# Second feed-forward matrix in seven block products per pair of slabs

**Profile.** One profiled execution on the slowest core, in us unless ns is written; L12 is line 12 of the kernel. 1 busy time (PEld: TensorE's weight loads), 2 busy tenths in 40 slices (PEclk: granted clock), 3 DMA queues, 4 the chain that ended last, 5 costly groups with the idle time before them and its releaser, 6 DMA issues.

```text
span 1786.2 us, 23488 instructions
## 1 busy us (share of the span) xinstructions
PE 1760.0 (99%) x8784; PEld 1424.1 (80%) x8784; DVE 1220.5 (68%) x1786; ACT 711.5 (40%) x965; POOL 164.9 (9%) x40
## 2 busy tenths in 40 slices
PE   8999999999999999999999999999999999999998
PEld 8896888888888987788888888788656878888886
DVE  6368786877878456868877877864787545555556
ACT  5323442332434423452432333546785532222222
POOL 0000000000000000000000000000102244444442
PEclk9999999999999999999999999999999999999999
DMA  7330434333333242234333333263300222222221
GB/s 271 119 118 24 142 118 141 117 117 141 117 119 116 95 129 84 71 106 142 117 121 137 117 130 128 87 178 142 71 13 1 95 82 99 99 98 94 94 94 71
DMA packets 31727, 194.62 MB, mean 109 GB/s; under 512 B 5680, under 2 KB 6064, under 8 KB 9520
## 3 DMA queue, kind: packets, MB, share of 16 engines
q1 hardware_dynamic: 23184, 156.77, 25.0%
q10 hardware_dynamic: 8480, 36.97, 6.4%
HBM read 186.91 MB, written 2.11 MB: 106 GB/s over the span
## 4 chain that ended last, share of the span: by engine, by line
PE 91%; DVE 3%; issue 2%; ACT 1%; DMA 1%; POOL 0%; SPq 0%; DVEq 0%; ACTq 0%; PEldq 0%
PE ps L491 29%; PE ps L493 28%; PE ps L492 28%; PE ps L640 1%; PE ps L654 1%; DVE pb L2250 1%; DMA raw<-in_weights 1%; DMA x<-in_xin 0%; PE ps L662 0%; PE ps L912 0%; PE ps L827 0%; DVE wl L1733 0%; PE ps L562 0%; DVE nt L1701 0%; POOL wl L464 0%
## 5 line engine op out<-in xcount | busy, mean ns | idle before, releaser
L491 PE MATMUL ps<-xh,wh 128*128 128x512 f32 x1440 | 566.8, 394 | 6.2 <-DVE xl L1692 2.5
L493 PE MATMUL ps<-xh,wl 128*128 128x512 f32 x1440 | 561.0, 390 | 0.0
L492 PE MATMUL ps<-xl,wh 128*128 128x512 f32 x1440 | 560.5, 389 | 0.0
L1069 ACT ACTIVATE wh<-raw 128x2048 fp32r<-128x2048 f32 x143 | 273.6, 1915 | 455.9 <-DMA raw<-in_weights 451.4
L491 PEld LDWEIGHTS ps<-xh,wh 128*128 128x128 f32 x1440 | 270.3, 188 | 66.2 <-issue 4.9
L493 PEld LDWEIGHTS ps<-xh,wl 128*128 128x128 f32 x1440 | 270.3, 188 | 56.9
L492 PEld LDWEIGHTS ps<-xl,wh 128*128 128x128 f32 x1440 | 270.4, 188 | 56.4 <-issue 1.4
L1733 DVE TENSOR_TENSOR wl<-raw,wh 128x2048 fp32r<-128x2048 f32 x109 | 249.1, 2286 | 92.1 <-ACT wh L1069 92.0
L464 POOL TENSOR_TENSOR wl<-raw,wh 128x2048 fp32r<-128x2048 f32 x35 | 161.2, 4607 | 1593.3 <-ACT wh L1069 1494.1
L2339 DVE TENSOR_TENSOR ymix<-ymix,ps 128x512 f32<-128x512 f32 x112 | 74.3, 682 | 149.5 <-PE ps L493 144.8
L491 PE MATMUL ps<-wh,ah 128*128 128x512 f32 x432 | 170.9, 396 | 1.6 <-DVE yt L1974 1.6
(11 more groups left out here) (298 smaller groups left out, 2182.7 us busy)
## 6 DMA issues: line engine op xcount, KB each, us to landing
raw<-in_weights SPq DMA_DIRECT2D x144, 1024.0 KB, 4.8
adab<-in_ada ACTq DMA_DIRECT2D x22, 1024.0 KB, 4.8
t<-in_cst ACTq DMA_DIRECT2D x1, 3200.0 KB, 10.2
turned<-q ACTq DMA_DIRECT2D x8, 256.0 KB, 4.2
turned<-k ACTq DMA_DIRECT2D x8, 256.0 KB, 4.2
adab_tail<-in_ada ACTq DMA_DIRECT2D x2, 1024.0 KB, 9.6
out_y<-x SPq DMA_DIRECT2D x8, 256.0 KB, 2.0
x<-in_xin SPq DMA_DIRECT2D x3, 512.0 KB, 8.4
```

Source lines behind the costliest of these rows:

```text
L491: pe.matmul(out, w_hi, m_hi, start=start, stop=False)
L492: pe.matmul(out, w_hi, m_lo, start=False, stop=False)
L493: return pe.matmul(out, w_lo, m_hi, start=False, stop=stop)
L1069: act.activation(wh[:, s, :], raw[:, s, :], ACT.Copy).then_inc(hi_made, 1)
```

**Timings so far.**

| what | value |
|---|---|
| time, median of 3 | 1787.2 us |
| profiled execution, own time | 1788.01 us |
| its span in the trace | 1786.2 us |
| PE busy over the span | 1760.0 us (99%) |
| DVE busy over the span | 1220.5 us (68%) |
| from 1500 to 1700 us: PE / DVE / ACT / POOL busy of 200 us | 200.0 / 104.1 / 53.6 / 84.3 us |
| from 1760 us to the end, 26 us: PE / DVE busy | 20.19 / 17.90 us |
| PE waits after 1385 us that a semaphore explains | 2.6 us in all |
| DMA of one slab of 1024 KB, issue to landing, median | 4.8 us |
| ACT, high part of one slab, 128x2048 | 1.92 us |

**Task.**

```python
D_FF_2 = 4 * D_MODEL
...
        h = modulate(rms_norm_2(x, pre_norm_mlp[l]), sh2, sc2)
        y = jnp.square(jax.nn.relu(h @ w_ff1[l])) @ w_ff2[l]
        x = x + (1.0 + g2[:, None, :]) * rms_norm_2(y, post_norm_mlp[l])
```

**Change tried.** The hidden columns of two groups (512) and the 512 tokens are each cut into two blocks of 256, and the output columns into two of 512. For the first seven pairs of groups the second matrix is applied in seven block products on sums and differences of blocks, in place of eight block products on the blocks (`down2_step`, 12 matmuls each). VectorE makes four sums of the activation (`sum_a`) and four of the weights (`sum_w`); ScalarE and VectorE make the high and low parts of all seven operands on either side. Six of the seven products are added by VectorE into accumulators of their own (`add_step`), the seventh stays in two PSUM banks over all pairs. After the seventh pair the accumulators are joined into the outputs (`join`, 14 additions), and the last pair is done by plain products (`last_down2`). The low parts of the slabs move from GpSimd to VectorE (`low_up`), and the blocks of the second matrix come 2 MB at a time. GpSimd's clearing of `ymix` is gone.

```diff
+UPS = NG2 + 2
+FOURS = NG2 // 2
+BLOCKS2 = FF0 + UPS
+STEPS = 7
+STEP_BANKS = (2, 4, 2, 4, 2, 6, 4)
+ADDED = (0, 1, 2, 3, 4, None, 5)
+LOW_ORDER = (0, 3, 1, 2, 4, 5, 6)
+SUM_STEPS = (0, 1, 2, 4)
+W_SLOTS = 4
+ADDS = 12 * (FOURS - 1)
+JOINS = 14
...
+        w2h = at("w2h", [P, W_SLOTS, 2, S], F32R, arena)
+        w2s = at("w2s", [P, W_SLOTS, 2, S], F32, arena + 16384)
+        w2l = at("w2l", [P, W_SLOTS, 2, S], F32R, arena + 16384)
+        acc = at("acc", [P, 6, 2, S], F32, arena + 32768)
+        a2h = at("a2h", [P, STEPS, 2, GRP], F32R, arena + 57344)
+        a2s = at("a2s", [P, STEPS, 2, GRP], F32, arena + 71680)
+        a2l = at("a2l", [P, STEPS, 2, GRP], F32R, arena + 71680)
+        h2 = at("h2", [P, 3, 2, S], F32, arena + 86016)
+        fin = at("fin", [P, KT, S], F32, arena)
+        both = at("both", [P, 2, RING * SLABW], F32, wh_at)
+        raw2 = both[:, :, (RING - 1) * SLABW:RING * SLABW]
...
                 for s in range(RING):
                     load(i * RING + s, s)
-            for n in range(SLABS // RING * RING, SLABS):
-                load(n, n % RING)
+
+            def load_up(f):
+
+                sp.wait_ge(slab_used, (FF0 + f - (2 if f >= 3 else 3)) + 1 + RING)
+                sp.dma_start(raw[:, up_slot(f), :], weights[FF0 + f, :, :]).then_inc(raw_loaded[up_slot(f)], 16)
+
+            def load_blocks(four):
+
+                if four == 0:
+                    sp.wait_ge(slab_used, FF0 + 1 + RING)
+                else:
+                    sp.wait_ge(w_split, STEPS * four)
+                n = BLOCKS2 + 2 * four
+                sp.dma_start(raw2, weights[n:n + 2, :, :].rearrange("a p c -> p a c")).then_inc(raw_loaded[RING - 1], 16)
+
+            load_up(1)
+            load_up(2)
+            load_blocks(0)
+            load_up(3)
+            for four in range(1, FOURS):
+                load_up(2 * four + 2)
+                load_up(2 * four + 3)
+                if four < FOURS - 1:
+                    load_blocks(four)
...
-            pool.memset(ymix[:, :, :], 0.0).then_inc(zeroed, 1)
             low(FF0, FF0 % RING)
...
+            def up2(f):
+
+                n, s = FF0 + f, up_slot(f)
+                if f == 0:
+                    slab_fm(n, s, 0, fresh=(nl_ready, 5 * KT), half=half_done)
+                else:
+                    pe.wait_ge(rl_ready, 2 * f - 1)
+                    slab_fm(n, s, 0, half=half_done, ready=(slab_split, OWN + f), ms=(0,))
+                    pe.wait_ge(rl_ready, 2 * f)
+                    slab_fm(n, s, 0, ready=(slab_split, OWN + f), ms=(1,))
+
+            def down2_step(four, q):
+
+                pe.wait_ge(a_split, STEPS * four + LOW_ORDER.index(q) + 1)
+                pe.wait_ge(w_split, STEPS * four + q + 1)
+                s = w_slot(four, q)
+                for p in range(2):
+                    if q >= 2 and q < 5:
+                        pe.wait_ge(y2_added, 12 * four + 2 * ADDED[q - 2] + p + 1)
+                    elif q == 6:
+                        pe.wait_ge(y2_added, 12 * four + 2 * ADDED[3] + p + 1)
+                    elif q < 2 and four:
+                        pe.wait_ge(y2_added, 12 * (four - 1) + 2 * ADDED[(4, 6)[q]] + p + 1)
+                    for g in range(2):
+                        t = slice(p * P, (p + 1) * P)
+                        a = place(four, g)
+                        fresh = g == 0 and (q != 5 or four == 0)
+                        last = product(bank(STEP_BANKS[q] + p), a2h[:, q, a, t], a2l[:, q, a, t], w2h[:, s, g, :], w2l[:, s, g, :],
+                                       fresh, g == 1 and (q != 5 or four == FOURS - 2))
+                    last.then_inc(down2_done, 1)
+
+            def last_down2(o):
                 i, f = divmod(o, 2)
...
+                n = NG2 + f
+                s = up_slot(n)
+                b = (2, 3, 4, 5, 0, 1, 2, 3)[o]
+                if o < 2:
+                    pe.wait_ge(y2_added, ADDS - 4 + o + 1)
+                elif o < 4:
+                    pe.wait_ge(y2_added, ADDS - 2 + o - 2 + 1)
+                elif o < 6:
+                    pe.wait_ge(rl_ready, 2 * NG2 - 1 + o - 4)
+                else:
+                    pe.wait_ge(y2_added, ADDS + JOINS + o - 6 + 1)
+                for g in range(2):
+                    for r in range(2):
+                        kb = 2 * g + r
+                        w = slice(kb * S, (kb + 1) * S)
+                        t = slice(i % 2 * P, (i % 2 + 1) * P)
+                        a = place(FOURS - 1, g)
+                        last = product(bank(b), a2h[:, 2 * r + i // 2, a, t], a2l[:, 2 * r + i // 2, a, t],
+                                       wh[:, s, w], wl[:, s, w], kb == 0, kb == 3)
+                last.then_inc(down2_done, 1)
             pe.wait_ge(nt_odd, 5)
...
+            for f in range(4):
+                up2(f)
+            for four in range(FOURS - 1):
+                if four:
+                    up2(2 * four + 2)
+                    up2(2 * four + 3)
+                for st in range(STEPS):
+                    down2_step(four, st)
+            pe.wait_ge(a_split, STEPS * (FOURS - 1) + 4)
+            pe.wait_ge(slab_split, OWN + NG2)
+            for o in range(KT):
+                if o == 1:
+                    pe.wait_ge(slab_split, OWN + NG2 + 1)
+                last_down2(o)
...
+            def rectify(f, r):
+
+                four, g = divmod(f, 2)
+                if r == 0:
+                    act.wait_ge(half_done, LAYERS * W_OUT + 1 + f + 1)
+                else:
+                    used(FF0 + f)
+                if four >= 2 - g:
+                    act.wait_ge(a_split, STEPS * (four - 1 + g))
+                h = h2[:, h_buffer(f), r, :]
+                act.activation(h, bank(r), ACT.Relu).then_inc(rl_ready, 1)
+                act.wait_ge(rl_ready, 2 * f + r + 1)
+                act.activation(h, h, ACT.Square).then_inc(h_ready, 1)
+
+            def high_up(f):
+
+                high(FF0 + f, up_slot(f), FF0 // RING + 1 + (f - 1) // 2)
+
+            def high_a(four, q):
+
+                if four == FOURS - 1:
+                    src = h_block(four, q % 2, q // 2)
+                elif q in SUM_STEPS:
+                    src = a2s[:, q, :, :]
+                else:
+                    src = h_block(four, int(q == 3), int(q != 5))
+                if four < FOURS - 1 and q in SUM_STEPS:
+                    act.wait_ge(a_sum, 4 * four + SUM_STEPS.index(q) + 1)
+                else:
+                    act.wait_ge(h_ready, 4 * four + 4)
+                    if four:
+                        act.wait_ge(down2_done, step_done(four - 1, q))
+                act.activation(a2h[:, q, :, :], src, ACT.Copy).then_inc(a_high, 1)
...
+            def high_w(four, q):
+
+                s = w_slot(four, q)
+                if q < 4:
+                    act.wait_ge(w_sum, 4 * four + q + 1)
+                    src = w2s[:, s, :, :]
+                else:
+                    act.wait_ge(raw_loaded[RING - 1], (FF0 // RING + 2 + four) * 16)
+                    act.wait_ge(down2_done, w_slot_free(four, q))
+                    src = w_block((1, 0, 1)[q - 4], (1, 0, 0)[q - 4])
+                act.activation(w2h[:, s, :, :], src, ACT.Copy).then_inc(w_high, 1)
+
+            rectify(0, 0)
+            rectify(0, 1)
+            rectify(1, 0)
+            for st in range(4):
+                high_w(0, st)
...
+            for st in range(3, STEPS):
+                high_a(0, st)
+            rectify(2, 1)
+            high_up(4)
+            rectify(3, 0)
+            rectify(3, 1)
+            for four in range(FOURS - 1):
+                if four:
+                    for st in range(4, STEPS):
+                        high_a(four, st)
+                    rectify(2 * four + 2, 0)
+                    for st in range(4):
+                        high_w(four, st)
+                    rectify(2 * four + 2, 1)
+                    rectify(2 * four + 3, 0)
+                    high_up(2 * four + 4)
+                    rectify(2 * four + 3, 1)
+                for st in range(4, STEPS):
+                    high_w(four, st)
+                high_a(four + 1, 0)
+                high_a(four + 1, 1)
+                high_up(2 * four + 5)
+                high_a(four + 1, 2)
+                high_a(four + 1, 3)
             for t in range(NT):
...
+                act.wait_ge(y2_added, ADDS + JOINS + 2 * t + 1)
+                act.activation(sqb2[:, 0, :], joined(2 * t), ACT.Square, accum_out=tn[:, 0, t:t + 1]).then_inc(ysq_ready, 1)
...
+            def low_up(f):
+
+                dve.wait_ge(hi_made, FF0 + f + 1)
+                s = up_slot(f)
+                dve.tensor_tensor(wl[:, s, :], raw[:, s, :], wh[:, s, :].bitcast(F32), ALU.subtract).then_inc(slab_split, 1)
+
+            def sum_a(four, q):
+
+                if four:
+                    dve.wait_ge(down2_done, step_done(four - 1, q))
+                if q == 0:
```

(265 more changed lines are left out.)

49 lines of the change are left out of this document (17 added, 32 removed).

**Forecast.** The prediction took TensorE to bound the stage and summed 1787.2 - 19.3 (fewer matmuls) + 1 (start) + 4 (end) + 2 (steady waits) = 1774.9 us; it predicted 1775 us, range 1768 to 1784.

**Outcome.** Run time went down by 1.2%.

The kernel after takes 1765.38 us, the median of 4 runs (1765.11 to 1766.28), where the kernel before took 1786.91 us beside it (1785.93 to 1787.41). The ratio is 0.9883 with a 95% interval of 0.9871 to 0.9895: 21.5 us faster. The profiled execution took 1765.11 us, with a span of 1763.3 us.

What follows compares the result with a forecast made beforehand.

Steps and rivals of the forecast that it cites:

- fewer matmuls on a full TensorE: In the stage TensorE is full; 12 of 192 matmuls go from each of seven pairs, 84 x 0.2295 = 19.3 us saved.
- the mean of the old loop: In the stage before, 192 matmuls repeat every 44.07 us, so each matmul was priced at 0.2295 us.
- VectorE fits under TensorE: In each steady pair VectorE's low parts, sums and bank additions were to take 33.8 of 41.3 us.
- short waits in the steady pairs: Between the stage's start and end, an allowance of 2 us, with little or no waiting expected.
- the strongest way to slower: VectorE's waits stretch a pair from 33.8 to about 45 us, total about 1798 us; slower by over 0.2% had 0.07.
- The start of the stage: First pair hangs on a 2 MB load and the work behind it; TensorE waits about 2 us, net loss 1 us.
- the GpSimd clearing that goes: At the start of the stage, dropping this clearing was to save about 1 us.
- The end: 14 joins (9.6 us) precede about 18 us of VectorE work, against 22 us of plain products; last addition about 4 us later.

**Why the prediction was right about the cause and wrong about the size.**

**Main cause: fewer matmuls on a full TensorE.** The forecast was that TensorE bounds the stage and that taking away 84 of 768 matmuls of 128x512 is worth 19.3 us. That held. With one block product of each pair run twice, so that TensorE does eight products again and all else stays, the kernel took 1784.32 us, 18.9 us more than the 1765.38 us with seven.

**The term left out: the matmuls that stay became quicker.** The forecast priced every matmul at the mean of the old loop, 0.2295 us. That mean mixed two kinds: about 0.227 us in the first matrix and 0.233 us in the second. The change also moved the weights of 588 matmuls into new tiles, and these now run at 0.227 us: 588 x 0.006 = 3.5 us. This is the step of the forecast that failed: it took the cost of the matmuls that stay as unchanged and gave no reason. The cause is the place of the operands in SBUF. Weight slabs start at a multiple of 64 bytes, the old activation parts 32 bytes off one; the new block weights and activation parts are both 32 bytes off. With the new weights moved by 32 bytes the kernel took 1769.0 us, 3.6 us more, which lies inside the predicted range of 1768 to 1784 us; with only the activations of the kernel before moved by 32 bytes, it took 1781.3 us in place of 1786.57 us. So 3.6 of the 21.5 us are a by-product of where the tiles lie, and the kernel before gets 5.3 us from the same thing without any new product.

**VectorE fits under TensorE.** The forecast of 33.8 us of VectorE work in 41.3 us a pair was right in every size (683 ns for a bank addition, 2293 for a slab's low part, 1221 and 690 for the low parts of weights and activations). In the trace VectorE is busy for 31.6 us of a pair, because its records overlap a little. The 2 us allowed for short waits in the steady pairs did not come: from 1500 to 1700 us PE is busy for 200.0 of 200 us. The period of a pair is 40.87 us, so the strongest way to slower, VectorE stretching it to 45 us, is far off.

**The start of the stage: a loss of 1 us was forecast, a gain of 0.7 us came.** The chain was the right one (2 MB load, sums of weights, sums of activations, low part of the fourth slab), and PE did wait for that low part, but for 0.6 us, not 2 us. The 2 MB landed 8.5 us after they were issued, behind the first slab's product. Against that the forecast set a saving of about 1 us from the GpSimd clearing that goes. A wait of 1.3 us did go, but the reason was wrong and the size was luck: the clearing had ended 38 us ahead of that wait's end. TensorE waited there for ScalarE's two relus, the second of which ended 0.13 us before it went on; the kernel after waits for one bank at a time, and its first matmul on the second slab comes 0.06 us behind the first relu. This is read from the code and the two traces; no run changed it alone.

**The end: a loss of 4 us was forecast, 1.8 us came.** VectorE does run behind in the tail, by the 14 joins of 9.3 us (9.6 us forecast). The forecast set these joins and about 18 us for all eight additions, gains and updates against 22 us of TensorE's plain products. That makes 5.6 us, and it does not say how 4 us came of it. Only seven additions, seven gains and six updates precede the last addition, and they took from 1743.20 to 1757.47 us, 14.3 us.

Together: the start (+1 to -0.7), the end (+4 to +1.8), the steady waits (+2 to 0) and the quicker matmuls (-3.5 that was missing) make 9.4 us. The 84 matmuls that went were of the slower kind, 84 x 0.233 = 19.6 us in place of 19.3, another 0.3 us: 9.7 us, against the 9.5 us between 1774.9 us and 1765.4 us. Each allowance for loss was too large, and the one gain not seen pointed the same way. Within the stage the terms also close: 84 x 0.233 + 588 x 0.006 + 0.7 = 23.8 us, where PE's first to last matmul shrank by 23.5 us.

**What to carry to other kernels.**

Where one engine has no gap, a change that takes work from it pays in full, even if another engine goes to nearly 80% busy, as long as every bank is freed before its next use; lay that order out by time, and then do not add a second allowance for waits. Price each kind of instruction from its own start-to-start distance, not from the mean of a loop that mixes kinds. When a change moves tiles, compare the old and the new start addresses of both operands of a matmul.

**What the runs showed of the hardware.**

A float32r matmul of 128x128 by 128x512 takes about 0.227 us when its two operands lie alike within 64 bytes, and about 0.233 us when one starts at a multiple of 64 and the other 32 bytes off; it did not matter which of them was off, or that both were. The trace of the kernel after has both mixed cases in its first two layers, where the weights start on a multiple and the activations 32 bytes off one, beside matmuls of slabs and `xl`, which both start on a multiple (the first name is the moving operand):

```profile
L562 PE MATMUL ps<-xl,wh 128*128 128x512 f32 x1440 | 560.4, 389 | 0.0
...
L562 PE MATMUL ps<-al,wh 128*128 128x512 f32 x176 | 69.6, 396 | 0.0
...
L562 PE MATMUL ps<-wl,ah 128*128 128x512 f32 x176 | 69.5, 395 | 0.0
```

The price is 6 to 7 ns, close to 3% of a matmul, shown by moving the weights in one kernel (+3.6 us over 588 matmuls) and the activations in the other (-5.3 us over 768). Only a shift of 32 bytes was run; other shifts, and which part of the engine it is, stay open. The Trainium skill, in "SBUF — State Buffer", section "Operand start alignment", tells only which starts are allowed and says "This is about legality, not speed"; these runs add that a legal start has a price in time.

VectorE's low part of an activation, 128x512, took 2350 ns in the mean in this stage before, and 690 ns after, with GpSimd idle. That mean also mixes two kinds. Of its 32 low parts before, 18 met no low part of a slab on GpSimd for more than 0.05 us, and they took 0.68 to 0.69 us; the 14 that ran beside one took 4.4 to 4.75 us, and each ended about 0.55 us after GpSimd did. VectorE, then GpSimd, before:

```profile
1521.16 0.69 DVE L2331 TENSOR_TENSOR al<-ab,ah 128x512 fp32r<-128x512 f32 x1
1521.95 0.69 DVE L2339 TENSOR_TENSOR ymix<-ymix,ps 128x512 f32<-128x512 f32 x1
1522.56 4.47 DVE L2331 TENSOR_TENSOR al<-ab,ah 128x512 fp32r<-128x512 f32 x1
```

```profile
1521.87 4.62 POOL L464 TENSOR_TENSOR wl<-raw,wh 128x2048 fp32r<-128x2048 f32 x1 [6.34 <-ACT wh L1069]
```

The addition between them has one input from PSUM, and beside GpSimd it still took 0.69 us. So an estimated 53 us of VectorE's 1220.5 us before (14 low parts, each about 4.5 us in place of 0.69) were time lost beside GpSimd and not work. The Trainium skill, in "GPSIMD Engine Reference", section "Specifications", says that GpSimd shares its SBUF interfaces with VectorE and that instructions with two SBUF inputs meet contention; the trace agrees with it, at 0.69 us without and 4.47 us with GpSimd's work. No run changed GpSimd's work alone.
